# A router that is computed transposed, and a routing chain with its last block in halves

**Profile.** How to read it: one execution, slowest core, us unless ns; L and a number is a source line. 1 busy time by engine, 2 the same in 40 slices (tenths; PEclk the granted TensorE clock), 3 DMA queues, 4 the chain that set the end, 5 groups by cost and what they waited for, 6 DMA issues and landing times.

```text
span 1020.0 us, 12972 instructions
## 1 busy us (share of the span) xinstructions
PE 958.9 (94%) x5174; PEld 676.5 (66%) x5174; DVE 392.3 (38%) x535; ACT 331.8 (33%) x482; POOL 2.7 (0%) x13
## 2 busy tenths in 40 slices
PE   8999999999999999999999889999999896978974
PEld 7888788788888888888888546637373532626331
DVE  5746666575555455465443103020202020110204
ACT  5435554744333433444445121111211110111123
POOL 1000000000000000000000000000000000000000
PEclk9999999999999999999999989999999898999988
DMA  9755545459656556666878998999999999999995
GB/s 322 256 197 195 165 158 187 169 176 296 203 194 215 191 191 222 223 236 222 290 285 308 406 421 365 421 419 421 421 420 421 421 421 422 420 421 421 422 401 200
DMA packets 93233, 310.15 MB, mean 304 GB/s; under 512 B 11464, under 2 KB 12544, under 8 KB 71424
## 3 DMA queue, kind: packets, MB, share of 16 engines
q1 hardware_dynamic: 93184, 309.45, 79.8%
HBM read 307.33 MB, written 2.10 MB: 303 GB/s over the span
## 4 chain that ended last, share of the span: by engine, by line
PE 71%; DMA 12%; SPq 11%; ACT 2%; issue 1%; DVE 1%; DVEq 0%; ACTq 0%
PE bank L1386 15%; PE bank L1388 15%; PE bank L1387 15%; SPq L452 11%; DMA pair<-in_w_e_up 10%; PE bank L1694 6%; PE bank L1752 5%; PE bank L1799 3%; PE bank L1713 2%; PE bank L1676 2%; DMA pair<-in_w_e_down 2%; PE bank L1702 1%; PE bank L1456 1%; PE bank L1464 1%; PE bank L1393 1%
## 5 line engine op out<-in xcount | busy, mean ns | idle before, releaser
L900 DVE TENSOR_TENSOR wlo<-raw,whi 128x2048 fp32r<-128x2048 f32 x91 | 208.4, 2291 | 194.6 <-ACT whi L552 194.6
L552 ACT ACTIVATE whi<-raw 128x2048 fp32r<-128x2048 f32 x91 | 174.4, 1917 | 250.9 <-PE bank L1388 246.5
L1386 PE MATMUL bank<-whi,actT_hi 128*128 128x512 f32 x576 | 227.2, 394 | 0.6 <-DVE wlo L900 0.5
L1388 PE MATMUL bank<-wlo,actT_hi 128*128 128x512 f32 x576 | 224.6, 390 | 0.0
L1387 PE MATMUL bank<-whi,actT_lo 128*128 128x512 f32 x576 | 224.4, 390 | 0.0
L1694 PE MATMUL bank<-pair,xe 128*32 128x512 f32 x896 | 114.8, 645 | 23.8 <-DMA pair<-in_w_e_up 23.8
L1386 PEld LDWEIGHTS bank<-whi,actT_hi 128*128 128x128 f32 x576 | 108.2, 188 | 24.0 <-DVE wlo L900 1.2
L1388 PEld LDWEIGHTS bank<-wlo,actT_hi 128*128 128x128 f32 x576 | 108.1, 188 | 22.9
L1387 PEld LDWEIGHTS bank<-whi,actT_lo 128*128 128x128 f32 x576 | 108.3, 188 | 21.5
L1752 PEld LDWEIGHTS bank<-sel,resid 128*128 128x128 f32 x480 | 105.9, 311 | 8.7 <-issue 7.5
L1752 PE MATMUL bank<-sel,resid 128*128 128x128 f32 x480 | 108.6, 385 | 1.0 <-DVE sel L1231 1.0
(11 more groups left out here) (215 smaller groups left out, 725.9 us busy)
## 6 DMA issues: line engine op xcount, KB each, us to landing
pair<-in_w_e_down SPq DMA_DIRECT2D x64, 1024.0 KB, 26.1
pair<-in_w_e_gate SPq DMA_DIRECT2D x56, 1024.0 KB, 26.5
pair<-in_w_e_up SPq DMA_DIRECT2D x56, 1024.0 KB, 26.1
raw<-in_w_gate SPq DMA_DIRECT2D x64, 512.0 KB, 4.5
raw<-in_w_in SPq DMA_DIRECT2D x56, 512.0 KB, 4.9
raw<-in_w_out SPq DMA_DIRECT2D x32, 512.0 KB, 4.9
raw<-in_w_branch_a SPq DMA_DIRECT2D x16, 512.0 KB, 4.5
raw<-in_w_branch_b SPq DMA_DIRECT2D x16, 512.0 KB, 4.6
```

Source lines behind the costliest of these rows:

```text
L552: return act.activation(whi[slot][:], src, ACT.Copy)
L900: dve.tensor_tensor(wlo[s][:], raw[:, k, :], whi[s][:], ALU.subtract).then_inc(lo_made, 1)
L1386: pe.matmul(o, x_hi, w_hi, start=start, stop=False)
L1388: return pe.matmul(o, x_hi, w_lo, start=False, stop=stop)
```

**Timings so far.**

- median of three runs: 1020.64 us (1019.77 to 1020.7)
- the profiled execution: 1021.76 us, span 1020.0 us
- TensorE busy: 958.9 us, 94% of the span
- VectorE, ScalarE busy: 392.3 us, 331.8 us
- from HBM: 307.33 MB; 421 GB/s in most slices from 700 us on
- 532 to 553 us: 286 GB/s
- 553 to 560 us, 560 to 571 us: 411 and 376 GB/s
- 627 to 747 us: TensorE busy 115.62 of 120 us, 409 GB/s
- 747 to 1003 us: TensorE busy 220.96 of 256 us, 416 GB/s

**Computes.**

```python
h = h + merged @ w_out
xn2 = rms_norm(h, norm_ffn_g)
# hierarchical_moe, t = xn2:
group_prob = softmax(t @ w_router_group + b_router_group)       # 4 groups
g_val, g_idx = top_k(group_prob, 1)
exp_logits = t @ w_router_expert + b_router_expert              # 32 experts
in_group = exp_logits of the chosen group                       # 8 experts
e_val, e_idx = top_k(in_group, 2)
e_w = softmax(e_val) * g_val
out = sum over experts: (silu(t @ w_gate) * (t @ w_up) * weight) @ w_down   # FF = 256
h = h + out
return rms_norm(h, norm_final_g)
```

**Modification.**

- The router's products for blocks 0 to 2 swap their operands: weights (40 columns) stationary, 256 tokens moving, even and odd quarters into two column groups of one bank. The transposed sums are copied to SBUF (`lgT`) and come back into the logits by one product per token tile with a matrix `both` that adds the two groups. Block 3 stays as it was.
- The second token tile of the last block is evicted, squared, turned and copied in two halves; the last half's squares are VectorE's.
- The root is taken of the mean on ScalarE, with the epsilon as its bias, and the reciprocal on VectorE gives the norm; before, the order was the other.
- The laid-out tiles of the first gather (`tiles0`) are scaled with the norm, so the products of its first two quarters use `hot` alone, whose rows come one token tile at a time; `sel` is made behind it for the rest.
- Two conversions of indices to float are left out; the comparison reads the integers.
- The filler products are 14 and 2 instead of 4, 18 and 8. Slots 16 and 17 are loaded ahead of slot 8.

```diff
             for k, n in enumerate((15, 10, 11, 8)):
+                if k == 3:
+                    await_used(sp, DENSE - 3)
+                    load_slot(16)
+                    load_slot(17)
                 sp.wait_ge(lo_made, DENSE_RAW + DENSE - ROUND + k + 1)
                 load_slot(n)
-            await_used(sp, DENSE - 3)
-            load_slot(16)
-            load_slot(17)
...
+            def root_of_sum(k):
+                cols = slice(TT * k, TT * k + TT)
+                act.wait_ge(ssq_made, cols.stop)
+                act.activation(ms[:, cols], ssq[:, cols], ACT.Sqrt, scale=1.0 / D,
+                               bias=eps[:, 0:1]).then_inc(mean_made, TT)
...
-            residual_squares(NC - 1, range(0, 1))
+            C0, HALF = (NC - 1) * COLS, COLS // 2
+            OUT0 = 2 * (A1 + A2 + NC) + 2 + 2 * (NC - 1)
+
+            def last_squares(t, h):
+                act.wait_ge(acc_free, OUT0 + t + 1)
+                act.wait_ge(sq_h_made, 2 * (NC - 1) + 2 * t + h + 1)
+                act.activation(sq_h[:, 0:HALF], resid[:, t, C0 + h * HALF:C0 + (h + 1) * HALF], ACT.Square,
+                               accum_out=ssq_h[:, t, NC - 1 + h:NC + h]).then_inc(sq_h_made, 1)
+
+            def last_turned(h):
+                act.wait_ge(hT_h_full, 2 * NC + h)
+                act.activation(hT[:, 2 * h:2 * h + 2, P:2 * P],
+                               bank[3 - h][:, h * HALF:(h + 1) * HALF].rearrange("p (k t) -> p k t", k=2),
+                               ACT.Copy).then_inc(hT_h_made, 1)
+
+            last_squares(0, 0)
             residual_turned(NC - 1, range(0, 1))
-            residual_squares(NC - 1, range(1, 2))
-            residual_turned(NC - 1, range(1, 2))
-            root(2)
+            last_squares(0, 1)
+            last_squares(1, 0)
+            last_turned(0)
+            last_turned(1)
+            root_of_sum(2)
 
             def lay_out(q):
 
                 for t in range(TT):
                     act.activation(tiles0[q][:, :, t, :],
                                    resid[:, t, :].rearrange("p (d k) -> p k d", k=KT)[:, 4 * q:4 * q + 4, :],
-                                   ACT.Copy).then_inc(tiles0_made, 1)
-
-            act.wait_ge(sq_h_made, TT * NC + 1)
+                                   ACT.Copy, scale=rstd[:, 2 * TT + t:2 * TT + t + 1]).then_inc(tiles0_made, 1)
+
+            act.wait_ge(acc_free, OUT0 + TT + 1)
+            act.wait_ge(rstd_made, 3 * TT)
             lay_out(0)
-            act.wait_ge(lg_full, TT)
+            act.wait_ge(lg_full, TT + 1)
             lay_out(1)
...
+            def inverse_root(k):
+                cols = slice(TT * k, TT * k + TT)
+                dve.wait_ge(mean_made, cols.stop)
+                dve.reciprocal(rstd[:, cols], ms[:, cols]).then_inc(rstd_made, TT)
...
+            order.link(dve.tensor_tensor(both[:], ident[:, 0:NR], ident[:, 64:64 + NR], ALU.add))
...
+            dve.wait_ge(lg_full, 1)
+            dve.tensor_copy(lgT[:], bank[7][:, 0:T]).then_inc(member_made, 1)
 
             dve.wait_ge(resid_in, 16 * TT)
 
-            def evac_last(t):
+            C0, HALF = (NC - 1) * COLS, COLS // 2
+
+            def evac_last(t, c0, c1):
                 await_chunk(dve, t, acc_full, NC - 1 + (A1 + A2 + NC), ROUND * (NC - 1) + (ROUND * D_ROUND0 + 3))
-                h = resid[:, t, (NC - 1) * COLS:NC * COLS]
-                dve.tensor_tensor(h, bank[t][:], h, ALU.add).then_inc(acc_free, 1)
-
-            evac_last(0)
-            evac_last(1)
-            dve.wait_ge(sq_h_made, TT * NC + 1)
+                h = resid[:, t, C0 + c0:C0 + c1]
+                dve.tensor_tensor(h, bank[t][:, c0:c1], h, ALU.add).then_inc(acc_free, 1)
...
-            evac_last(0)
-            evac_last(1)
-            dve.wait_ge(sq_h_made, TT * NC + 1)
+                h = resid[:, t, C0 + c0:C0 + c1]
+                dve.tensor_tensor(h, bank[t][:, c0:c1], h, ALU.add).then_inc(acc_free, 1)
+
+            evac_last(0, 0, COLS)
+            evac_last(1, 0, HALF)
+            evac_last(1, HALF, COLS)
+            dve.wait_ge(acc_free, 2 * (A1 + A2 + NC) + 2 + 2 * NC + 1)
+            order.mark(dve.scalar_tensor_tensor(out=sq_h[:, HALF:COLS], in0=resid[:, 1, C0 + HALF:C0 + COLS], scalar=1.0,
+                                                in1=resid[:, 1, C0 + HALF:C0 + COLS], op0=ALU.mult, op1=ALU.mult,
+                                                accum_out=ssq_h[:, 1, NC:NC + 1]))
+            order.wait()
+            dve.wait_ge(sq_h_made, TT * NC + 2)
             dve.tensor_reduce(ssq[:, 2 * TT:3 * TT], ssq_h[:], AX_X, ALU.add).then_inc(ssq_made, TT)
-            inverse_mean(2, D)
+            inverse_root(2)
             dve.wait_ge(br_in, 32)
             for t in range(TT):
                 dve.wait_ge(rstd_made, 2 * TT + t + 1)
-                dve.wait_ge(lg_full, t + 1)
+                dve.wait_ge(lg_full, t + 2)
...
-            order.link(dve.tensor_copy(gif[:], gi8[:]))
             order.link(dve.tensor_tensor(gmember[:], slot_no[:, 0:NG].unsqueeze(1).broadcast_to([P, TT, NG]),
-                                         gif[:, :, 0].to_broadcast([P, TT, NG]), ALU.is_equal))
+                                         gi8[:, :, 0].to_broadcast([P, TT, NG]), ALU.is_equal))
...
-            order.link(dve.tensor_copy(eif[:], ei8[:]))
             order.link(dve.tensor_tensor(chosen[:], slot_no[:, 0:EPG].unsqueeze(1).unsqueeze(1).broadcast_to([P, TT, 2, EPG]),
-                                         eif[:, :, 0:2].to_broadcast([P, TT, 2, EPG]), ALU.is_equal))
+                                         ei8[:, :, 0:2].to_broadcast([P, TT, 2, EPG]), ALU.is_equal))
...
+            def pick_first():
+
+                for t in range(TT):
+                    dve.tensor_tensor(hot[:, t], slot_one[:, 0:CAP].unsqueeze(1).broadcast_to([P, QUAD, CAP]),
+                                      pos[:, t, 0:QUAD].to_broadcast([P, QUAD, CAP]),
+                                      ALU.is_equal).then_inc(sel_made, 1)
+                dve.wait_ge(sel_made, TT)
+                dve.tensor_tensor(sel[:].rearrange("p t e s -> p t (e s)"), hot[:].rearrange("p t e s -> p t (e s)"),
+                                  rstd[:, 2 * TT:3 * TT].to_broadcast([P, TT, P]), ALU.mult).then_inc(sel_made, 1)
...
-            pick(0)
+            pick_first()
...
-            def route(n, t):
-
-                pe.wait_ge(hT_h_made, 2 * n + 2 + t + 1)
+            def turn_half(h):
+
+                pe.wait_ge(acc_free, 2 * (A1 + A2 + NC) + 2 + 2 * (NC - 1) + h + 2)
+                for q in (2 * h, 2 * h + 1):
+                    c0 = (NC - 1) * COLS + q * P
+                    mm = pe.transpose(bank[3 - h][:, q * P:(q + 1) * P], resid[:, 1, c0:c0 + P], ident[:])
+                mm.then_inc(hT_h_full, 1)
+
+            def route_turned(n):
+
+                pe.wait_ge(hT_h_made, 2 * n + 4)
                 for q in range(4):
-                    mm = pe.matmul(bank[4 + 2 * t][:, 0:NR], hT[:, q, t * P:(t + 1) * P], wr[:, 4 * n + q, :],
-                                   start=(n == 0 and q == 0), stop=(n == NC - 1 and q == 3))
-                if n == NC - 1:
+                    c = 64 * (q % 2)
+                    mm = pe.matmul(bank[7][c:c + NR, 0:T], wr[:, 4 * n + q, :], hT[:, q, :],
+                                   start=n == 0 and q < 2, stop=n == NC - 2 and q > 1)
+                if n == NC - 2:
                     mm.then_inc(lg_full, 1)
+
+            def route_last(t, quarters=range(4)):
+
+                for q in quarters:
+                    if q == 0:
+                        pe.wait_ge(hT_h_made, 2 * NC + t + 1)
+                    pe.matmul(bank[4 + 2 * t][:, 0:NR], hT[:, q, t * P:(t + 1) * P], wr[:, 4 * (NC - 1) + q, :],
+                              start=q == 0, stop=False)
+
+            def route_sums(t):
+
+                return pe.matmul(bank[4 + 2 * t][:, 0:NR], lgT[:, t * P:(t + 1) * P], both[:], start=False, stop=True)
...
-                for t in range(TT):
-                    route(n - 1, t)
+                route_turned(n - 1)
                 out_piece(n, 3, (lambda: turn_residual(NC - 1, 0)) if n == NC - 1 else None)
 
-            route(NC - 1, 0)
-            turn_residual(NC - 1, 1)
-            keep_clock(4, actT_hi[1][:].rearrange("p k t -> p (k t)")[:, 0:COLS], bank[5][:])
-            route(NC - 1, 1)
-            keep_clock(18, actT_hi[1][:].rearrange("p k t -> p (k t)")[:, 0:COLS], bank[5][:])
+            route_last(0)
+            turn_half(0)
             pe.wait_ge(member_made, 1)
+            route_sums(0).then_inc(lg_full, 1)
+            turn_half(1)
+            route_last(1, range(2))
+            pe.wait_ge(hT_h_made, 2 * NC + 3)
+            route_last(1, range(2, 4))
+            route_sums(1).then_inc(lg_full, 1)
+            keep_clock(14, actT_hi[1][:].rearrange("p k t -> p (k t)")[:, 0:COLS], bank[5][:])
+            pe.wait_ge(member_made, 2)
```

(41 more changed lines are left out.)

**Estimate beforehand.** TensorE's chain of waits through output projection and routing was taken to bound the start of the experts, the weight stream having room. Terms 2.4 and 1.7 us: 1020.6 - 4.1 = 1016.5 us, 8 in 10 between 1014.2 and 1018.9.

**After the run.** New time over old: 0.9958, so close to no change.

The kernel after takes 1015.77 us (median of five runs, 1015.06 to 1017.3), before 1020.64 us in the same runs; the ratio is 0.9958, with an interval of 0.9947 to 0.9969, so 4.3 us less, between 3.2 and 5.4. The profiled execution has a span of 1014.6 us (1020.0 before).

The account below looks back on a forecast made before the run.

Parts of the forecast that it names:

- The turned router saves 0.8 us a block, 2.4 us in three.: Output projection: 8 router instructions in two column groups, estimated 0.9 us a block against 1.71 us; 2.4 us over three blocks.
- The routing is 1.7 us shorter.: Between the last output-projection block and the first expert products: earlier logits, dropped casts and earlier gather, together 1.7 us.
- the halves: Last eviction of the routing chain done in halves, second half's squares on VectorE: logits an estimated 0.4 us sooner.
- The casts: Routing chain: two casts of 0.17 us plus their hand-overs leave, 0.4 us.
- The start of the gather: Routing: product of one-hot rows and norm leaves the path, one tile's rows suffice; with shorter filler about 0.9 us.
- The one-hot rows start the gather, and the shorter filler lets them.: Before the first experts: one tile's one-hot rows suffice to begin; with the shorter filler in front, about 0.9 us.
- All of it passes through, since the stream had room; slots 16 and 17 only lengthen that room.: Weight stream: some 3.5 us idle from 624 to 632 us, so 2.4 and 1.7 us pass whole; earlier slots add slack.
- A shifted phase may lose or win a fall of the clock.: First quad, fourth product: the clock fell, 5.34 instead of 3.64 us; a shifted phase may lose or win such a fall.
- The feared way to a slower kernel: 16 fillers instead of 30 halve the clock from the first experts on: 9.3 us more, 1025.8 us; chance of slower 0.03.

**Why the prediction was right, and which step was not.**

The forecast was 1016.5 us, 4.1 us below before, and the kernel takes 1015.77 us, with a ratio that stands for 4.3 us (3.2 to 5.4).

**The main cause.** TensorE reaches the first expert products 3.7 us sooner, because the router's products and the routing steps in front of them are shorter, and the measured gain of 4.3 us (3.2 to 5.4) holds all of it. Measured from the turns of the first output block to the first expert product, the stretch is 75.27 us before and 71.57 us after. With everything of the change kept and only the filler products lengthened until that stretch was 75.26 us again, the kernel ran at 0.9997 of before (0.9984 to 1.001): no gain that the runs resolve. With the routing steps alone the stretch was 2.22 us shorter and the time 3.0 us; with the turned router alone 1.30 us shorter and the time 1.9 us.

**"The turned router saves 0.8 us a block, 2.4 us in three."** Over-sized; this is the step that missed. Two column groups do run side by side: 16 instructions of 1.71 us became 8 of 0.99 us. But the group was estimated at 0.9 us without its edges: the first turned product starts 0.32 us behind the dense product in front of it, where dense products follow each other by 0.23 us, and the first dense product behind the group takes 0.43 us of the chain, where behind the old group it was 0.31 us. A block got 0.54 us shorter (24.48 to 23.94 us), and the last product of the output projection started 1.7 us sooner with the router turned alone. The Trainium skill, TensorEngine Tiling (Array Packing), Tiling Modes, Key Properties, says that a change of the tiling mode drains TensorE; the larger gap at the edge agrees with that and doesn't prove it. The same page of the Trainium skill, Performance Considerations, proposes just this exchange of the stationary and the moving operand where the moving side has at most 64 columns, and its Overview, Theoretical Speedup, gives up to twice the speed for that; here the group's was 1.71 / 0.99 = 1.7 times. The forecast also had no term for what the transposed sums cost in the routing: with the router turned in the kernel before it was 0.41 us, about 0.2 us for each of two more products on the path, and 0.22 us in the kernel after.

**"The routing is 1.7 us shorter."** It was 2.0 us (12.63 to 10.61). The logits came 0.38 us sooner by the halves (0.4 forecast), and that is after they had paid for the summing products: with the router not turned it was 0.60 us. The casts gave 0.42 us (0.4 forecast). The start of the gather gave 1.06 us behind the ranks (0.9 forecast). Not forecast were 0.24 us before the ranks, where the old 18 fillers ended after the members were there. The two misses, 0.7 us too much and 0.3 us too little, leave the forecast of 4.1 us 0.4 us above the 3.7 us of the chain. That the time, with 4.3 us, lies closer to it than the chain does is in part luck.

**"The one-hot rows start the gather, and the shorter filler lets them."** Both are needed. With the gather back on rows times norm and the short filler, the experts came 0.61 us later. With 18 and 8 fillers but the new rows, they came 1.63 us later: the rows of both tiles were ready at 559.25 us, and the gather waited for fillers until 560.4 us. The old rows, times the norm, were ready at 559.71 us, so what the new ones save is then hidden completely.

**"All of it passes through, since the stream had room; slots 16 and 17 only lengthen that room."** The runs agree. Between 620 and 628 us the stream still idles for 2.0 us after the change (3.5 us between 624 and 632 us before). With the two slots in their old place the experts started no later on their way, the ratio was 0.9968 (0.9949 to 0.9987), and of the room there 0.5 us were left. So the runs show no gain of the order of the slots by itself, but without it the change would have used nearly all the room in that stretch.

**"A shifted phase may lose or win a fall of the clock."** The profiles show one: the granted clock is 0.59 in 588 to 592 us before, half speed (1.2 GHz) for most of it, and the fourth group of gate and up products takes 5.34 us instead of 3.64. The change's own profile has the group at 3.64 us, which makes its span look 1.7 us better than the chain explains (5.3 us at the point where the stream takes over, 3.6 of them the earlier experts). It isn't counted as gain. The prediction saw only the fall in the fourth group; before has a second one in the down products of the first quad, at 599 us, and after has only one, at 593 us.

How much of that is the change's doing stays open. From the first expert product to the second quad's first group it was 62.1 to 62.5 us in the three profiles of kernels with both the old router and the old routing steps, 60.6 to 60.8 us in six others, and 59.15 us, without any fall, in the change with 18 and 8 fillers. Fewer fillers don't explain it: with the router turned alone and all 30 fillers the fourth group took 3.64 us, and with the old kernel and 20 of them the fall only moved, to the folds (the products that bring an expert's rows together behind gate and up) and the down products. Nor does the place of the experts: held back to where they were, the changed kernel had 60.67 us. The times speak against the whole of it: that kernel should then have been at 0.998 of before, and was at 0.9997 (0.9984 to 1.001). They don't speak for none of it either: with 18 and 8 fillers the chain gave 2.07 us and the time 3.7 us (2.3 to 5.0). So whether part of the distance between 3.7 and 4.3 us is the clock's is not shown; the interval covers both.

The feared way to a slower kernel, a halved clock from the first experts on because of fewer fillers, did not come: with 16 of them in place of 30 the first three groups took 3.64 us each, as before.

**What to carry to other kernels.**

Before a gain on a chain is added up, find what waits for it: here a weight stream with 3.5 us of idle time let the whole gain of TensorE through, with 2.0 us of it left afterwards; no run here used that room up. Filler products that keep an engine warm stand in its order of work, so they have to be cut with the chain that they bridge; an earlier operand behind a filler of the old length gains nothing. For changes under half a per cent, compare a stretch of the profile between two fixed events: two profiles of the same kernel agreed in it to 0.01 us (75.27 and 75.26), while its runs spread over 2 us and more. Where the clock can fall behind that stretch, one profile of each kernel doesn't say how much of a difference in span belongs to the change.

**What the runs showed that was not expected.**

- Small products in two column groups have an edge: 8 instructions of 256 columns took 0.99 us, and a block gained only 0.54 of the 0.72 us by which the group itself was shorter.
- The granted clock fell to half (1.2 GHz) in the first quad in nine of the ten profiles: twice for some 3 us in both profiles of before, at 588 and 599 us (0.59 and 0.70 in windows of 4 us), once for nearly 7 us in before with shorter fillers, once for some 3 us in six others, among them after at 593 us, and not at all in one. In before the first fall began in or just behind a wait of 1.15 us for ScalarE, in most others it began around two short waits in front of the down products, once amid the folds; the same waits stand in the profile without a fall. Kernels with nearly the same start of the quad had the fall at nearly the same place: at 593 us in after, with the old slots, and with the gather on rows times norm.
- What a fall costs depends on what runs: 32 fold products took 3.79 us and 4.64 us with it, while the down products went from 7.07 us without a fall to 8.77 us, and to 9.21 us in the longest one.
- Two summing products for the transposed router cost about 0.2 us each on the path, 0.41 us together, where 0.2 us had been expected for both; in the kernel with the last block in halves both together cost 0.22 us.
